# The start of the down projection: GpSimd's weight splits no longer wait for VectorE, and two of VectorE's sums move ahead

### What does this kernel compute?

```python
def swiglu(x, w_in, w_out):
    gu = x @ w_in
    return (jax.nn.silu(gu[..., :D_FF]) * gu[..., D_FF:]) @ w_out

# first_block
h = h + 0.5 * rmsnorm(swiglu(rmsnorm(h, gn[0]), ffn_w_in[i, 0], ffn_w_out[i, 0]), gn[1])
...                                     # mixer
h = h + 0.5 * rmsnorm(swiglu(rmsnorm(h, gn[4]), ffn_w_in[i, 1], ffn_w_out[i, 1]), gn[5])
# second_block
h = h + 0.5 * swiglu_2(rms_norm(h, ffn1_norm[l]), ffn1_w_gate[l], ffn1_w_up[l], ffn1_w_down[l])
...                                     # mixer
h = h + 0.5 * swiglu_2(rms_norm(h, ffn2_norm[l]), ffn2_w_gate[l], ffn2_w_up[l], ffn2_w_down[l])
```

### Which lines change?

On GpSimd the wait for all six `hid_ready` counts between the low part of down weights 0 and that of down weights 1 is gone. On VectorE, at the end of the up projection, the sums T2 and T4 of the first half move ahead of `hidden(end)`: T2 between the low parts of hidden tiles 3 and 4, T4 behind that of tile 5. No instruction that computes is added or removed.

```diff
@@ pool_down @@
-        unit(0)
-        pool.wait_ge(ffn_s["hid_ready"], ffn_at[i]["hid_ready"] + DOWN_CONV)
-        for j in range(1, KD):
+        for j in range(KD):
             unit(j)
         lo(0, "A11")
         for d in (1, 2):
@@ vector, end of the up projection @@
         end = (None, NFAST - 1)
         body(end)
         corner(end)
-        hid_lo(3, 6)
+        hid_lo(3, 4)
+        dve_x_sum(v, i, "T2", 0)
+        hid_lo(4, 6)
+        dve_x_sum(v, i, "T4", 0)
         hidden(end)
-        dve_x_sum(v, i, "T2", 0)
-        dve_x_sum(v, i, "T4", 0)
         dve_down(v, i)
```

### Where does the old version spend its time?

The page is one execution under the profiler, slowest core; times in us unless marked ns, Lnnn a source line. Parts: engine busy times, 40 slices in busy tenths (PEclk is TensorE's granted clock), DMA queues, the critical chain, the costliest instruction groups (busy, mean ns, idle before and its releaser), DMA issues. The chain is left out here.

```text
span 1970.5 us, 38279 instructions
## 1 busy us (share of the span) xinstructions
PE 1915.8 (97%) x13945; PEld 1760.5 (89%) x13945; DVE 1453.4 (74%) x1940; ACT 1025.2 (52%) x1695; POOL 878.2 (45%) x521
## 2 busy tenths in 40 slices
PE   8999999999999999999999999999999999999998
PEld 8999999997779899989989998987775778999898
DVE  5977787785456987777798778777666548877876
ACT  5566654525224566664556666445245435666643
POOL 3454444634335455543635555244441044555433
PEclk9999999999999999999999999999999999999999
DMA  6233334322312233334323333343311022333332
GB/s 176 65 106 97 97 87 115 86 57 75 108 57 62 86 107 106 101 91 117 88 75 107 106 106 107 86 118 101 73 51 43 2 85 76 107 106 104 99 86 86
DMA packets 344605, 178.05 MB, mean 90 GB/s; under 512 B 18715, under 2 KB 340118, under 8 KB 344494
## 3 DMA queue, kind: packets, MB, share of 16 engines
q1 hardware_dynamic: 342640, 175.46, 31.4%
q10 hardware_dynamic: 1854, 1.07, 0.2%
HBM read 174.42 MB, written 2.10 MB: 90 GB/s over the span
## 5 line engine op out<-in xcount | busy, mean ns | idle before, releaser
L3399 PE MATMUL ps<-xop,whi 128*128 128x256 f32 (+1 forms) x4032 | 724.6, 282 | 14.1 <-ACT wa L845 7.8
L3399 PEld LDWEIGHTS ps<-xop,whi 128*128 128x128 f32 x4032 | 622.5, 189 | 16.8 <-POOL wlo L595 8.5
L3399 PE MATMUL ps<-xop,wlo 128*128 128x256 f32 (+1 forms) x2016 | 568.8, 282 | 0.0
L536 POOL TENSOR_TENSOR wlo<-raw,whi 128x1024 fp32r<-128x1024 f32 x94 | 234.0, 2498 | 382.4 <-ACT whi L697 372.3
L595 POOL TENSOR_TENSOR wlo<-raw,whi 128x512 fp32r<-128x512 f32 x212 | 292.4, 1383 | 219.4 <-ACT whi L827 219.4
L3399 PEld LDWEIGHTS ps<-xop,wlo 128*128 128x128 f32 x2016 | 380.2, 189 | 0.0
L827 ACT ACTIVATE whi<-stage 128x512 fp32r<-128x512 f32 x216 | 136.6, 632 | 208.6 <-DVE stage L1933 130.9
L3337 PE MATMUL ps<-xop,whi 128*128 128x256 f32 (+1 forms) x896 | 215.4, 284 | 12.3 <-DVE hT L2123 7.5
L3076 PE MATMUL ps<-xhi,whi 128*128 128x512 f32 (+2 forms) x624 | 211.7, 369 | 1.7 <-DVE xlo L1829 1.5
L3076 PE MATMUL ps<-xlo,whi 128*128 128x512 f32 (+2 forms) x624 | 205.2, 358 | 0.0
L3076 PE MATMUL ps<-xhi,wlo 128*128 128x512 f32 (+2 forms) x624 | 204.7, 357 | 0.0
(11 more groups left out here) (463 smaller groups left out, 4001.3 us busy)
## 6 DMA issues: line engine op xcount, KB each, us to landing
raw<-in_ffn_w_in SPq DMA_DIRECT2D x88, 512.0 KB, 3.8
raw<-in_ffn_w_gate SPq DMA_DIRECT2D x44, 512.0 KB, 3.8
raw<-in_ffn_w_up SPq DMA_DIRECT2D x44, 512.0 KB, 3.9
raw<-in_ffn_w_out SPq DMA_DIRECT2D x32, 512.0 KB, 4.4
raw<-in_ffn_w_down SPq DMA_DIRECT2D x32, 512.0 KB, 4.4
raw<-in_a_w_in SPq DMA_DIRECT2D x24, 512.0 KB, 4.0
raw<-in_w_in SPq DMA_DIRECT2D x19, 512.0 KB, 3.9
raw<-in_ffn_w_out SPq DMA_DIRECT2D x16, 384.0 KB, 3.5
```

The source lines that it names most:

```text
L536: pool.tensor_tensor(wlo[:, u % SLOTS, :], raw[:, u % SLOTS, :], whi[:, u % SLOTS, :].bitcast(F32), ALU.subtract).then_inc(lo_done, 1)
L3399: ins = pe.matmul(ps[:, bank_, 0:h], w[l][:, k * P:(k + 1) * P], x[r][:, k * h:(k + 1) * h], start=start and k == 0 and q == 0, stop=k == ...
```

### What were the times without the change?

| | |
|---|---|
| median of three runs | 1972.32 us (1972.28 to 1977.85) |
| profiled execution: its own time | 1972.32 us |
| its span | 1970.5 us |
| TensorE matmuls | 1915.8 us busy (97%) |
| TensorE weight loads | 1760.5 us (89%) |
| VectorE | 1453.4 us (74%) |
| ScalarE | 1025.2 us (52%) |
| GpSimd | 878.2 us (45%) |
| mean granted TensorE clock | 0.993 of full speed |

### Did it help?

Slower: a run takes 1.1% more time than it did.

The changed kernel takes 1997.78 us (median of four runs, 1995.77 to 2000.44) beside 1974.8 us before, a ratio of 1.011 (95% interval 1.0092 to 1.013). It is slower, as forecast, but by 22 to 23 us and not by 13; the time lies above the range of 1974 to 1996 us. All 31 executions of it on record in that comparison lie between 1989.66 and 2001.16 us.

What follows compares the result with a forecast made beforehand. TensorE was taken to bound the span; 5.3 us of waits less 1.1 given back, net 4 us for each of three FFNs plus 3 for the first, made 15, shaded to 13: 1985 us, range 1974 to 1996.

Steps and rivals of the forecast that it cites:

- the first FFN: Down projection of FFN 0: a net loss of 3 us, as its split 4 comes too late to disturb tile 5.
- the lateness: Low parts of hidden tiles 4, 5 and last hidden tile reach TensorE late: net 4 us for each of three FFNs.
- the shading: Whole kernel: the summed 15 us lowered to 13, since some of the delay may be caught up in later waits.
- Alternation: VectorE and GpSimd, both reading two operands from SBUF: whoever comes second waits out the other's instruction; one split alone 1.83 us.
- Waiting per FFN: TensorE waits in unit 0 some 2.3 us for tile 4, about 2 for tile 5; unit 1 waits 1: about 5.3.
- Given back: Down projection: the 1.1 us wait for T4's low part goes, since VectorE's backlog is then no longer the later one.
- The other side of the forecast: Low parts still in time, VectorE's sums earlier, T4 wait of 1.1 us vanishes in four FFNs: about 1967.5 us; faster 0.07.

### Why the direction was right and the size too small

The prediction said that TensorE bounds the stretch, that GpSimd's weight splits and VectorE's instructions with two inputs in SBUF shut each other out one instruction at a time, and that without GpSimd's wait the low parts of hidden tiles 4 and 5 and the last hidden tile would come late. It summed this to 5.3 us of waiting per FFN of 512 tokens, gave 1.1 us back, took 3 us for the first FFN, came to 15 and shaded that to 13 us. The kernel became 22 to 23 us slower, and in the traces, in the stretches from the end of the up projection to the copy of the last ordinary down unit, 21.0 us.

The mechanism of the lateness was right. What failed is the sum: of the 8.0 us between 13 and 21.0, 5.0 are TensorE's clock, which had no term in it, 2 are the shading, and 1.8 are the lateness in the three FFNs of 512 tokens (4 us forecast and 4.6 measured for each: the waits came out 0.7 us smaller than the 5.3, but the 1.1 us given back did not come back); the first FFN takes 0.8 off. The forecast of 1985 us also stood on a time before of 1972.3 us, and the one compared was 1974.8, so 2.5 us of the miss in the time are scatter.

**The main cause.** The removed wait had kept GpSimd from splitting weights while VectorE made the last low parts, and T2 in their midst gave GpSimd one more turn. Neither part alone does all of this. With the order changed and GpSimd's wait kept the kernel took the time of before (1972.4 against 1972.9 us), and low parts 4 and 5 took 1.28 us together. With the wait removed and the old order it took 1980.3 us, and the four stretches grew by 6.2 us. With both it took 1997.8 us, the stretches grew by 21.0, low parts 4 and 5 took 4.53 us in place of 1.3, and TensorE waited 11.1 us for low parts and 2.2 us for the last hidden tile, where it had waited for neither.

**Alternation: right.** VectorE's and GpSimd's instructions came in the forecast order. Forecast, counted from low part 3 being issued: T2 ends after 4.3 us, low part 5 after 9.3. Measured in the third FFN: 4.0 and 8.5. That only instructions with two SBUF inputs are shut out is seen in the two halves of the last hidden tile, equal in size: the half with an input in PSUM took 0.41 us beside a running split, the other 1.70. The Trainium skill, page "SBUF — State Buffer", section "Who interferes with whom", says that a VectorE instruction with two SBUF inputs contends with a GpSimd instruction that reads SBUF. The same page, section "Summary: rules for kernel authors", says that the second one to issue is then fully blocked until the first finishes. The trace agrees, with 2.88 us beside GpSimd's splits for a T2 that takes 1.22 us alone.

**Waiting per FFN: a little too large.** The forecast had 2.3 us for tile 4, 2 us for tile 5 and 1 us for the last hidden tile. Measured in the third FFN were 1.65, 1.25 and 0.93 us of idle time, 3.8 in all, and at full clock the stretch became 4.6 us longer; the other 0.8 us are in TensorE's busy time, 36.2 us for the same 158 matmuls that took 35.5 before. Low part 5 came 0.8 us earlier than forecast. In the first FFN, where 3 us were forecast, the stretch grew by 2.2 us.

**Given back, 1.1 us per FFN: this step failed.** I took the wait for the low part of T4 for a backlog of VectorE that a delayed TensorE would hide. It stayed: 4.4 us over four FFNs against 4.8 before. VectorE had worked off the backlog of the ordinary units long before. In the third FFN of the kernel before it stood idle for 2.08 us some 13 us ahead of the low part of T4, and the changed kernel stood idle for 5.87 us at its first weight sum of the block-wise part:

```profile
1236.46 1.23 DVE L2213 TENSOR_TENSOR wlo<-raw,whi 128x1024 fp32r<-128x1024 f32 x1 [2.08 <-ACT whi L952]
```

```profile
1241.62 1.23 DVE L2172 TENSOR_TENSOR ps<-raw 128x1024 f32<-128x1024 f32 x1 [5.87 <-issue]
```

By the trace the low part of T4 is late for another meeting with GpSimd, which both kernels have. This is the trace of the kernel before, VectorE and GpSimd at that place:

```profile
1249.52 3.32 DVE L2152 TENSOR_TENSOR wab_r<-wa,xop 128x1024 fp32r<-128x1024 f32 x1
1252.75 1.21 DVE L2152 TENSOR_TENSOR wab_r<-wb,hid_r 128x1024 fp32r<-128x1024 f32 x1
```

```profile
1249.36 2.39 POOL L636 TENSOR_TENSOR wlo<-raw,whi 128x1024 fp32r<-128x1024 f32 x1 [22.07 <-ACT whi L952]
```

GpSimd, idle for 22 us, begins a split 0.16 us before VectorE begins the low part of T4, whose first half takes 3.32 us and its second, undisturbed, 1.21: 2.1 us more, against a wait of 1.1. After the change both moved along with TensorE:

```profile
1264.74 3.35 DVE L2151 TENSOR_TENSOR wab_r<-wa,xop 128x1024 fp32r<-128x1024 f32 x1
```

```profile
1264.59 2.41 POOL L636 TENSOR_TENSOR wlo<-raw,whi 128x1024 fp32r<-128x1024 f32 x1 [23.04 <-ACT whi L950]
```

That taking this split away would end the wait was not tried.

**The clock: missing from the sum, and the largest miss (5.0 us).** The forecast priced the waits at their own length and took matmuls at one speed. In the changed kernel, TensorE was busy for only about half of some 6 us, the granted clock fell to 0.50 of full speed (1.2 GHz), and the next unit took 1.6 us longer than its 4.2 us and its own wait of 0.9 us. With extra matmuls in the waits, the low parts as late as in the changed kernel, the clock stayed at 1.00, the stretches of the three FFNs shrank from 42.1 to 40.5 us in the mean, and in a comparison on one chip the median time fell from 1997.6 to 1992.6 us, though the intervals overlap a little. In another execution of the changed kernel the clock stayed up in one FFN with the same waits, and the stretch took 40.38 us; with the fall it took up to 42.54. In the FFNs of 512 tokens no single idle stretch was longer than 1.7 us where it fell. In the first FFN, with one wait of 2.4 us for a low part, the clock fell in three of the five executions that had this wait, and the stretch took 41.3 to 41.5 us there and 41.0 in the other two. What decides whether it falls stays open. The Trainium skill, page "TensorE: Matmul & The Clock Gate", section "What's actually happening", has the two levels, 1.2 and 2.4 GHz, and says that activity releases the throttle; the trace agrees, with 0.50 granted while the first matmuls after the waits ran and 1.00 again once they had run back to back.

**The shading of 2 us**, for delays caught up later, went the wrong way: hardly anything was. The sum as measured, with the clock's part as the remainder over 4.6 us per FFN, is 2.2 us for the first FFN, 4.6 us of lateness in each of the three others (13.8) and 5.0 us of clock in those three, 21.0 us of the 21.7 by which the profiled span grew.

The other side of the forecast, that the sums come earlier for nothing and the T4 wait goes, would have needed the low parts in time; low part 5 came 6 us later than before.

### What carries over to other kernels?

A wait that no data needs may still keep GpSimd quiet while VectorE does urgent work: before it is removed, count the VectorE instructions behind it that read two SBUF tensors, since each can cost nearly one whole GpSimd instruction beside itself (here 1.6 to 1.7 us each, beside a split of 1.83). Price TensorE's short, close waits above their own length (1.65, 1.25 and 0.93 us, 3.8 in all, cost 4.6 us at full clock and up to 2.2 us more where it fell), and look at the granted clock in steps of 2 us. Count a wait as given back only if a backlog causes it: here the waited-for engine had been idle for 2.08 us between that backlog and the wait, which the trace of the kernel before already showed. Where executions scatter by several microseconds, compare the stretches that the edit can reach, and look in the rest for a wait that only some of the executions have.

### What did the runs show of the hardware?

- Several short idle stretches with busy ones between them brought TensorE's clock down to 0.50, though the longest was 1.7 us; the same pattern in one FFN of another execution left it at 1.00. One stretch so took 40.38 us in one execution and 41.81 in another.
- One wait of 4.9 us for VectorE, far from the change, was there in five of eight profiled executions and absent in three; the changed kernel has one execution of either kind. The part of the program that holds it took 563 to 565 us with it and 557 to 558 without.
- When both engines had work queued, and VectorE's instruction had two inputs in SBUF, neither GpSimd nor VectorE got two turns in a row: four splits took 9.07 us where four times 1.83 us is 7.3, and T2 and low parts 4 and 5, with a split ahead of each, took 7.4 us where they take 2.5 undisturbed.
- Matmuls put into TensorE's waits, with useless results, lowered the median by 5.0 us (1997.61 to 1992.57 us, with intervals of the ratios that overlap a little).
